# Causal mask of the diagonal units: a fused VectorE operation on the probabilities in place of a bf16 product on TensorE

## The edit

The third product leaves the scores of diagonal units. VectorE handles the unit at the start of the next slot, ahead of its other work: it waits for the exponential, takes the minimum of p and 1e30 and multiplies by 0 or 1, in place, in one operation on the same 128 or 256 columns. A new semaphore, `p_masked`, counts these; the value products, GpSimd's sums and the last group's denominators wait for it. The masks in the constants change accordingly (semaphore and buffer names in two hunks are left out here).

```diff
@@ -191,7 +191,7 @@
         kept("home_pad", [P, ARENA - sum(cols for _, _, cols in HOME)])
         ident, causal, keep = kept("ident", [P, P]), kept("causal", [P, P]), kept("keep", [P, 4, NCH, GH])
-        ident_b, over_k = kept("ident_b", [P, P], BF16), kept("over_k", [P, 2 * P], BF16)
+        below = kept("below", [P, 2 * P])
         fcol = kept("fcol", [P, FH, NCH])
@@ -1012,9 +1012,8 @@
                         inverse(j)
                     if s == N_SLOTS - 16:
-                        dve.memset(over_k[:, 0:P], NEG)
-                        dve.tensor_copy(ident_b[:], ident[:])
-                        dve.tensor_copy(over_k[:, P:], masks[:, 1, :])
+                        dve.memset(below[:, 0:P], 0.0)
+                        dve.tensor_scalar(below[:, P:], masks[:, 1, :], 0.0, None, ALU.is_ge)
                         dve.tensor_scalar(causal[:], masks[:, 1, :], 0.0, None, ALU.is_ge).then_inc(inputs_ready, 1)
@@ -1146,6 +1145,11 @@
 
 
+def masked_through(s):
+
+    return sum(unit(u)[4] for u in range(s + 1))
+
+
 def adds_through(s):
@@ -1425,6 +1429,7 @@
                         for u in direct:
                             pe.wait_ge(p_ready, u + 1)
+                            pe.wait_ge(p_masked, masked_through(u))
                             for a in range(unit(u)[3] // P, 4):
@@ -1452,10 +1457,7 @@
                     keys = slice(kb * P, (kb + 1) * P)
                     pe.matmul(b[:, off:], K1[h % 2][:, keys], Q1[G % 4][:, off:], start=True, stop=False)
-                    mm = pe.matmul(b[:, off:], K2[h % 2][:, keys], Q2[G % 4][:, off:], start=False, stop=not diagonal)
-                    if diagonal:
-                        mm = pe.matmul(b[:, off:off + cut.stop - cut.start], ident_b[:], over_k[:, cut],
-                                       start=False, stop=True)
+                    mm = pe.matmul(b[:, off:], K2[h % 2][:, keys], Q2[G % 4][:, off:], start=False, stop=True)
                     mm.then_inc(scores_ready, 1)
@@ -1468,6 +1470,8 @@
                             pe.wait_ge(v_ready, 4 * i + g + 1)
                         pe.wait_ge(p_ready, s + 1)
+                        if unit(s)[4]:
+                            pe.wait_ge(p_masked, masked_through(s))
                         pe.matmul(pv[half, off:], v[i % 2][:, kb, j, :], p[s % PL][:, off:], start=kb < 2,
@@ -1636,6 +1640,8 @@
                         G = group_of(u)
                         pool.wait_ge(p_ready, u + 1)
+                        if kb == 1 or unit(u)[4]:
+                            pool.wait_ge(p_masked, masked_through(u))
                         total = acc[G % 2][:, off:]
@@ -1697,6 +1703,13 @@
                         dve.sem_inc(aux_used[m % AUX_BANKS], 1)
 
+                def mask(u):
+                    _, _, _, off, diagonal, cut = unit(u)
+                    if diagonal:
+                        dve.wait_ge(p_ready, u + 1)
+                        part = p[u % PL][:, off:off + cut.stop - cut.start]
+                        dve.scalar_tensor_tensor(part, part, -NEG, below[:, cut], ALU.min, ALU.mult).then_inc(p_masked, 1)
+
                 def finish(G):
@@ -1759,6 +1772,8 @@
                 dve.memset(K2[1][FD:FD + 2, :].bitcast(F32), 1.0).then_inc(K_rows_set, 1)
                 for s in range(END_SLOT + 1):
+                    if 0 <= s - 1 < N_UNITS:
+                        mask(s - 1)
                     for G in range(N_GROUPS - 1):
```

More of the change, by code:

```diff
@@ L1167, in sems @@
             return [sem(f"{name}{i}") for i in range(n)]
-        ident, ident_b, over_q, over_k, causal, keep, fcol = (
-            scr[n] for n in ("ident", "ident_b", "over_q", "over_k", "causal", "keep", "fcol"))
+        ident, over_q, below, causal, keep, fcol = (
+            scr[n] for n in ("ident", "over_q", "below", "causal", "keep", "fcol"))
         home = {n: scr[n] for n, _, _ in HOME}
@@ L1223, in mix @@
         (v_landed, aux_ready, v_ready, mcol_ready, max_diag_ready, row_ready,
-         scores_ready, p_ready, p_added, pv_done, odd_ready, both_ready, gated_ready, yb_ready) = (sem(n) for n in (
+         scores_ready, p_ready, p_masked, p_added, pv_done, odd_ready, both_ready, gated_ready, yb_ready) = (sem(n) for n in (
              "v_landed", "aux_ready", "v_ready", "mcol_ready", "max_diag_ready", "row_ready",
-             "scores_ready", "p_ready", "p_added", "pv_done", "odd_ready", "both_ready", "gated_ready", "yb_ready"))
+             "scores_ready", "p_ready", "p_masked", "p_added", "pv_done", "odd_ready", "both_ready", "gated_ready", "yb_ready"))
         norm_landed, half_w_ready, S_zeroed, XT_zeroed = (sem(n) for n in (
```

## The program it belongs to

```python
def _forgetting_attention(q, k, v, f_logit, f_bias):
    log_f = jax.nn.log_sigmoid(f_logit.astype(jnp.float32) + f_bias.astype(jnp.float32))
    cum = jnp.cumsum(jnp.moveaxis(log_f, 2, 1), axis=-1)
    scale = d ** -0.5
    for i in range(s // Q_BLOCK):
        lo, hi = i * Q_BLOCK, (i + 1) * Q_BLOCK
        logits = (jnp.einsum('bhqd,bhkd->bhqk', q[:, :, lo:hi], k[:, :, :hi]).astype(jnp.float32) * scale
                  + cum[:, :, lo:hi, None] - cum[:, :, None, :hi])
        logits = jnp.where(s_pos[None, :] <= t_pos[:, None], logits, -jnp.inf)
        p = jax.nn.softmax(logits, axis=-1)
        outs.append(jnp.einsum('bhqk,bhkd->bhqd', p.astype(v.dtype), v[:, :, :hi]))
```

## The kernel as it stood

| what | value |
|---|---|
| time, median of 3 runs | 1544.41 us (1542.01 to 1545.27) |
| span of the profiled execution | 1547.4 us |
| TensorE busy | 1502.4 us (97%) |
| VectorE busy | 907.7 us (59%) |
| ScalarE busy | 614.9 us (40%) |
| GpSimd busy | 544.9 us (35%) |
| stage `mix` in the trace | about 828 to 1354 us |

### One profiled run, no edit

One profiled execution on the slowest core, in us unless ns is written; L12 is line 12 of the kernel. 1 busy time (PEld: TensorE's weight loads), 2 busy tenths in 40 slices (PEclk: granted clock), 3 DMA queues, 4 the chain that ended last, 5 costly groups with the idle time before them and its releaser, 6 DMA issues. The chain is left out here.

```text
span 1547.4 us, 21741 instructions
## 1 busy us (share of the span) xinstructions
PE 1502.4 (97%) x7720; PEld 1145.9 (74%) x7720; DVE 907.7 (59%) x1500; ACT 614.9 (40%) x1211; POOL 544.9 (35%) x456
## 2 busy tenths in 40 slices
PE   7999999999999999999998999999999999989998
PEld 5888888888888888888875666666666666577886
DVE  8365555555513866760224776777677777637755
ACT  1336455463611111113113656566566566621100
POOL 2113112121220111111103678677676777801111
PEclk9999999999999999999998999999999999999999
DMA  6133525252566333323655674665647465325632
GB/s 264 48 93 118 154 63 171 72 169 71 148 113 134 129 129 106 106 82 95 136 141 146 178 191 123 173 163 153 150 138 189 126 165 169 89 72 157 202 112 96
DMA packets 185792, 206.40 MB, mean 133 GB/s; under 512 B 45948, under 2 KB 129276, under 8 KB 182652
## 3 DMA queue, kind: packets, MB, share of 16 engines
q1 hardware_dynamic: 185108, 203.17, 46.1%
q10 hardware_dynamic: 576, 1.84, 0.4%
HBM read 129.79 MB, written 75.17 MB: 132 GB/s over the span
## 5 line engine op out<-in xcount | busy, mean ns | idle before, releaser
L594 PE MATMUL bank<-x_hi,w_hi 128*128 128x512 f32 x992 | 394.2, 397 | 0.0
L594 PE MATMUL bank<-x_hi,w_lo 128*128 128x512 f32 x992 | 387.1, 390 | 0.0
L594 PE MATMUL bank<-x_lo,w_hi 128*128 128x512 f32 x992 | 386.4, 390 | 0.0
L1646 POOL TENSOR_TENSOR m_acc<-m_acc,m_p 128x512 f32<-128x512 f32 (+1 forms) x252 | 299.3, 1188 | 70.7 <-ACT m_p L1613 46.1
L622 POOL TENSOR_TENSOR w_lo<-w_raw,w_hi 128x512 fp32r<-128x512 f32 x64 | 93.3, 1479 | 482.6 <-ACT w_hi L681 482.6
L1613 ACT ACTIVATE m_p<-m_st,fcol 128x512 f32<-128x512 f32 (+1 forms) x320 | 200.3, 636 | 120.6 <-PE m_st L1455 60.1
L594 PEld LDWEIGHTS bank<-x_hi,w_lo 128*128 128x128 f32 x992 | 186.3, 188 | 40.0
L594 PEld LDWEIGHTS bank<-x_lo,w_hi 128*128 128x128 f32 x992 | 186.7, 188 | 36.2
L594 PEld LDWEIGHTS bank<-x_hi,w_hi 128*128 128x128 f32 x992 | 186.5, 188 | 35.9
L1681 DVE TENSOR_REDUCE maxima<-m_aux 128x1 f32<-128x512 f32 x188 | 127.1, 685 | 66.0 <-PE m_aux L1415 60.3
L937 DVE SCALAR_TENSOR_TENSOR bank<-arena,taps,bank 128x512 f32<-128x512 f32 x144 | 108.8, 756 | 75.5 <-ACT bank L722 72.1
(11 more groups left out here) (227 smaller groups left out, 2413.7 us busy)
## 6 DMA issues: line engine op xcount, KB each, us to landing
w_raw<-in_w SPq DMA_DIRECT2D x31, 512.0 KB, 3.9
dram_feat<-ring SPq DMA_DIRECT2D x48, 256.0 KB, 4.3
arena<-dram_gates SPq DMA_DIRECT2D x32, 256.0 KB, 5.0
o_y<-dram_mixT SPq DMA_DIRECT2D x16, 512.0 KB, 6.2
o_x<-in_x SPq DMA_DIRECT2D x16, 512.0 KB, 4.1
out<-o_res SPq DMA_DIRECT2D x15, 512.0 KB, 5.0
arena<-in_xT SPq DMA_DIRECT2D x7, 1024.0 KB, 8.2
K<-dram_k_hi SPq DMA_DIRECT2D x12, 512.0 KB, 8.3
```

The costliest lines, as they stand in the source:

```text
L594: mm = pe.matmul(banks[bank_of(s)][:], w[:, i % 2, k * P:(k + 1) * P], x[:, k, b * BLOCK:(b + 1) * BLOCK], start=(k == 0 and n == 0), stop ...
L1646: pool.tensor_tensor(total, total, p[u % PL][:, off:], ALU.add).then_inc(p_added, 1)
```

## Expected

The prediction took TensorE to bound the stage: 1544.4 us, less 15.4 us for the removed mask products, plus 6.4 us for waits and the last unit's chain, gave 1535.4 us. Predicted 1535 us, range 1526 to 1548.

## Timing with the edit

Change in run time: +0.72%.

The kernel became slower: 1555.87 us, median of 4 runs (1552.77 to 1556.7), against 1544.84 us for the kernel before (4 runs, 1542.01 to 1546.11). The ratio is 1.0072, with a 95% interval of 1.0052 to 1.0091. The profiled execution spans 1554.6 us, against 1547.4 us.

A forecast was written before the change was run, and what follows sets the result against it.

The forecast's parts named there:

- TensorE bounds the stage, so what leaves it comes off the end.: Stage the change touches: TensorE busy 98.18 us of 100, VectorE 75.85, so removed TensorE time shortens the kernel unless waits replace it.
- The product costs 0.12 us, 128 of them 15 us.: Mask products on TensorE in diagonal units' scores: each with its weight load about 0.12 us; removing 128 saves 15 us.
- 0.3 to 0.5 us for an operation on VectorE.: Each of 128 new VectorE mask operations between exp and its readers: 0.3 to 0.5 us, some 45 us more, fitting idle time.
- 0.2 us of wait for a diagonal quad, 6 us in all.: TensorE's value products waiting for the fourth mask: 0.2 us on average over 32 diagonal quads, 6 us in all.
- The last unit's longer chain adds 0.4 us.: At the last unit, the chain grows longer with the change and adds 0.4 us.
- The rival that was named: VectorE's backlog makes nearly every diagonal quad wait 0.8 us; TensorE idles 26 us for 15 us spared: 1555 us; slower 0.19.

## Review

### Why the prediction was wrong

Forecast were 1535 us and a gain with a chance of 0.66; measured were 1555.87 us, 0.72% slower.

**The main cause.** The mask operations held VectorE up for longer than forecast, where it was nearly full and TensorE stood close behind it. With all waits in place and VectorE only counting each unit, without an operation, the kernel took 1544.86 us; with the operations it took 1555.87 us. So the operations cost 11 us. They took 68 us of VectorE in all, where 45 us were forecast and 41 us are what they take when GpSimd rests.

That it matters what VectorE spends standing still for GpSimd, two kernels without any mask show. With 128 fused operations of the same kind and place, written to a spare tile that nobody waits for, the kernel took 1558.6 us; with 128 maxima over the same columns in their place, which GpSimd doesn't hold up, it took 1544.65 us. The ratios to the kernel before are 1.0101 (1.0069 to 1.0132) and 0.9997 (0.9976 to 1.0017). With no mask work at all the kernel took 1541.28 us. Of the 14 us between the first two not all is VectorE's time as such: the first also ran at a lower granted clock (0.980 to 0.987 over its four runs, 0.987 to 0.993 over the ten of the second). By the traces the clock makes at most 6.8 of the 14.6 us between their stages, which leaves about 8 to 14 us. Whether the lower clock came of the operations isn't shown; the changed kernel itself had 0.990 to 0.993, no lower than the kernel before (0.988 to 0.994). How its own 11 us divide between the masks' own time and standing still was not measured.

**"TensorE bounds the stage, so what leaves it comes off the end."** This step failed. It was read from an average: TensorE busy 98 us of 100, VectorE 76. In the first ten slots of each head VectorE was busy 81% of the time before the change and works in a fixed order, with four auxiliary banks between it and TensorE. There, with all mask work left out, the time did not fall (129.7 us for 127.8 us over seven heads, of which the clock makes 1.7 us at most). The whole net loss arose there: these slots grew by 10.9 us, the stage by 10.4 us. Elsewhere the kernel without any mask saved 5.8 us, and the changed kernel only 0.5 us: TensorE waited there at the value products, whose stretches on the diagonal grew by 11.2 us outside these slots and 10.4 us in them.

**"The product costs 0.12 us, 128 of them 15 us."** The size was off. With the product and everything in its place gone, the kernel went from 1546.71 to 1541.28 us: 5.4 us, or 0.04 us each. The single pair of starts was read rightly, and all starts agree with it: 14.3 us go with the mask products, 0.11 us each. But in the kernel without any mask 10.6 us come back at the score products. On the diagonal the second of them now stands before the next weight load or wait itself: from its start to the next one it took 0.174 us on average with a mask product behind it and 0.246 us without. With its mask product that was 0.286 us, so 0.04 us is what one product was worth.

**"0.3 to 0.5 us for an operation on VectorE."** It was 0.53 us on average, and the average hides two cases. Sorted by GpSimd's records in the trace of the changed kernel, the 128-column masks took 281 ns on average where GpSimd did nothing during one (32 of them), and 750 ns where GpSimd worked during more than half of it (48 of them, up to 1369 ns); with 256 columns it was 412 ns and 668 ns. The 340 ns that the estimate stood on belong to an operation with one input from PSUM, and that one stayed at 339 ns. Rows with the right memories stood in the trace of before, and they would have warned:

```profile
L1712 DVE TENSOR_TENSOR ring<-m_both,m_zb 64x512 f32<-64x512 f32 x32 | 30.7, 960 | 0.6 <-DVE recs L1696 0.2 <-DVE m_recs L1696 0.2
L1703 DVE TENSOR_TENSOR m_both<-m_pv,m_odd 64x512 f32<-64x512 f32 x32 | 21.7, 678 | 16.4 <-ACT m_odd L1604 16.4
```

Kind, shape and output memory are the same. The first has both inputs in SBUF, the second has one (`m_pv`) in PSUM. The first took 683 ns where GpSimd did nothing, and up to 1772 ns beside it; the second never took more than 684 ns.

**"0.2 us of wait for a diagonal quad, 6 us in all."** A quad is four units that TensorE multiplies by the values together. From the first value product of a diagonal quad to that of its fourth unit the changed kernel took 0.68 us more on average, 21.6 us over 32 quads (the starts of both traces compared): 12 did not wait, the other 20 took 0.2 us to 3.2 us more. Most masks (104 of 128) ended 1 to 4 us after their exponential.

**"The last unit's longer chain adds 0.4 us."** The last quad took 3.2 us more (one of the 32 above). Before the last two masks VectorE had a rescaling and a split for the next stage to do, as the timeline shows:

```profile
1356.15 0.84 ACT L1617 ACTIVATE m_p<-m_st,fcol 128x256 f32<-128x256 f32 x2 [1.41 <-PE m_st L1460]
...
1356.29 1.66 PE L1475 MATMUL m_pv<-m_p,m_v 128*64 128x512 f32 x4
1356.69 0.28 DVE L1711 SCALAR_TENSOR_TENSOR m_p<-m_p,below 128x128 f32<-128x128 f32 x1
...
1356.89 1.75 DVE L1732 SCALAR_TENSOR_TENSOR yb<-ring,m_rec_b 64x512 f32<-64x512 f32 x1
...
1358.57 1.21 DVE L1795 TENSOR_TENSOR o_y_lo<-o_y,o_y_hi 128x1024 fp32r<-128x1024 f32 x1
...
1359.70 0.61 DVE L1711 SCALAR_TENSOR_TENSOR m_p<-m_p,below 128x128 f32<-128x128 f32 x2
...
1360.12 0.95 PE L1475 MATMUL m_pv<-m_p,m_v 128*64 128x256 f32 x4 [2.17 <-DVE m_p L1711]
```

The last two exponentials were over by 1356.99, their masks began at 1359.70, and TensorE waited until 1360.12. The rescaling, with both inputs in SBUF, took 1.75 us here, beside GpSimd's sums, against 0.68 us where GpSimd did nothing.

**The rival that was named** (nearly every diagonal quad waits 0.8 us, 1555 us) met the time, but by luck in its terms: it had TensorE idle for 26 us and spared 15 us, and measured were 14.6 us of loss (1541.28 to 1555.87 us) and 5.4 us spared. It had the direction of the mechanism: TensorE's waits did outgrow what it was spared. What it missed is that the wait for the mask is only the place where the loss shows. With the same operations and no such wait the kernel was no faster (1558.6 us); TensorE then waited longer for VectorE at the auxiliary banks, whose products took 7.7 us more of the stage than without the operations, and part of the rest was the lower clock. With one more slot between exponential and value product the changed kernel took 1547.28 us, and the old one 1543.36 us. Their ratios to the kernel before are 1.0011 and 0.9989: the loss shrinks from 0.72% to 0.22%, although the masks took no less of VectorE (71.2 us), so the distance does matter. Being only counted up at that place in VectorE's order, without an operation, cost little: 1544.86 us.

**What stays open.** Which part of the fused operation meets GpSimd was not taken apart: the maximum differs from it in its single input and in its one column of output. That the inputs make the difference, and not the output, rests on rows of operations that were there anyway: the two of 64x512 above, which differ in the memory of one input alone, and the recurrence's operation, which writes 128 columns to SBUF, reads one input from PSUM, and kept its 339 ns. The real mask in a form that GpSimd doesn't hold up was not tried, so whether the change can pay in another form is not known. Nor is the 3.6 us between the kernel without mask work and the one that only counts settled: their profiled stages differ by 0.7 us only, and the ten runs of the second had a slightly lower granted clock (0.989 on average against 0.990).

### What to carry to other kernels

Before work is moved from a busy engine to an idler one, look at both in the very stretch where the work falls: an engine at 72% over a stage can be nearly full in ten slots of it, and with a fixed order and few buffers its delay becomes the other's. Price a VectorE operation by a row with the same kinds of memory for its inputs and with GpSimd at work as it will be; two inputs from SBUF beside a GpSimd that adds SBUF tiles made 281 ns into 750 ns. Then ask how many slots lie between that operation and whoever waits for it: here one slot more brought the loss from 0.72% to 0.22%.

### What the runs showed of the hardware

A VectorE operation with two inputs from SBUF that begins while GpSimd adds SBUF tiles lasts to the end of GpSimd's operation. Masks of 128 columns took 281 ns alone, 750 ns on average where GpSimd worked during more than half of one, and up to 1369 ns. Of the 51 that began while GpSimd was at work, 45 ended 0.14 to 0.15 us after GpSimd's operation. A maximum over one SBUF input of the same width took 276 ns, whether GpSimd worked or not, and 410 ns for 256 columns.

The other way round GpSimd is held up. Its sums of 512 columns took 1.28 us on average, but 1.58 us where they began during a VectorE operation with two SBUF inputs (45 of 199 after the change, 46 of 199 before it). The masks added little to that, since they are short and mostly came second: the mean of the sums was 1188 ns before and 1184 ns after.

The Trainium skill, "SBUF — State Buffer", section "SBUF: two separate sides", says that VectorE and GpSimd share a pair of SBUF ports as an exclusive lock: whichever of a GpSimd operation and a VectorE operation with two SBUF inputs starts first keeps it for its whole instruction, and the other is blocked. By that rule, the trace agrees: the mask that began 0.33 us into a GpSimd sum of 1.55 us ended 0.15 us after it, the sums that began during such a VectorE operation took 0.3 us longer, and the operations with one input from PSUM and the maximum with one input were not stretched.
